# Attention scores from one stacked product: key parts on 128 rows, queries copied twice, raw weights placed in the low part's buffer

### What does this kernel compute?

```python
xn = rms_norm(h, mix_norm_g)
proj = xn @ w_in                       # the first 3*512 columns are qa, ka, va
qah = rms_norm(split_heads(qa, 8), qn_a)
kah = rms_norm(split_heads(ka, 8), kn_a)
# in chunked_relpos_attention, over the band of 9 chunks:
scores = jnp.einsum('bhcqd,bhckd->bhcqk', qc, kb).astype(jnp.float32) * (dh ** -0.5)
scores = scores + bias[None, :, None]
probs = jax.nn.softmax(scores, axis=-1)
out = jnp.einsum('bhcqk,bhckd->bhcqd', probs, vb)
```

### What was edited?

The keys of a head are kept as a rounded high part on rows 0 to 63 and a low part (the value less its rounding) on rows 64 to 127. The normalised queries and keys are written twice side by side, so that one turn puts them on both halves; the queries are rounded (`qH`), and their low part (`qL`) is kept too. A score is two `float32r` products over 128 rows. The turning takes four fills for each tile instead of two, and each is emptied by ScalarE and then by VectorE. The projection pieces move one head forward (Q whole at head 0), the splitting of x from head 6 to head 4. The raw weights of group A have 8 slots in the place of the low part, instead of 4 of their own.

```diff
 class Weights:
-        self.raw = sbuf(c.nc, st, f"{name}_raw", [P, slots, width]) if raw is None else raw
         self.h = sbuf(c.nc, st, f"{name}_wh", [P, KD, width], F32R)
+        place = c.nc.sbuf_base
         self.l = sbuf(c.nc, st, f"{name}_wl", [P, KD, width], F32R)
+        if raw is None:
+            assert slots == KD
+            raw = c.nc.alloc_sbuf_tensor_at(f"{name}_raw", [P, KD, width], F32, offset=place)
+        self.raw = raw
...
-        pj = Filled(c, "a_pj", 5, [KT], [Q, K, V_, QT])
+        pj = Filled(c, "a_pj", 7, [QT0, KT0, QT1, KT1])
...
-        PIECES = [(Q, 0), (Q, 1), K, (V_, 0), (V_, 1), QT, KT]
+        PIECES = [Q, K, (V_, 0), (V_, 1), QT0, KT0, QT1, KT1]
...
# ScalarE, take
-                    i = act.activation(qT[:, t % 2], tiles(PJ[:]), ACT.Copy, scale=gq8[:])
+                    i = act.activation(qH[:, group(f), :], tiles(PJ[:]), ACT.Copy, scale=gq8[:])
+                else:
+                    at = (t % KEEP) * P
+                    i = act.activation(kS[:, group(f), at:at + P], tiles(PJ[:]), ACT.Copy, scale=gk[:])
...
# TensorE, fill
-                    for p in range(NP):
-                        mm = pe.transpose(PJ[:, p * P:(p + 1) * P], qkn[:, f - QT, p * P:(p + 1) * P], ident[:])
+                    for p, h in enumerate(range(AH)[group(f)]):
+                        twice = qkn[:, i, h].rearrange("p s e -> p (s e)")
+                        mm = pe.transpose(PJ[:, p * P:(p + 1) * P], twice, ident[:])
...
# TensorE, scores
-                    mm = pe.matmul(S[n % 2][:, at * P:(at + length) * P], qT[r, t % 2, p, :],
-                                   kT[r, p, slot * P:(slot + length) * P], start=True, stop=True)
+                    out, keys = S[n % 2][:, at * P:(at + length) * P], kS[:, h, slot * P:(slot + length) * P]
+                    pe.matmul(out, qH[:, h, :], keys, start=True, stop=False, skip_group_check=True)
+                    mm = pe.matmul(out, qL[:, h, :], keys, start=False, stop=True, skip_group_check=True)
...
# VectorE, take
-                    dve.tensor_scalar(kT[:, :, slot * P:(slot + 1) * P], tiles(PJ[:]), gk[:], None, ALU.mult).then_inc(pj.lo, 1)
+                if f in QTS:
+                    pj.wait_hi(dve, t, f)
+                    dve.scalar_tensor_tensor(qL[:, group(f), :], tiles(PJ[:]), gq8[:], qH[:, group(f), :].bitcast(F32),
+                                             ALU.mult, ALU.subtract).then_inc(pj.lo, 1)
+                elif f in KTS:
+                    low = kS[64:128, group(f), at:at + P]
+                    pj.wait_hi(dve, t, f)
+                    dve.scalar_tensor_tensor(low, tiles(PJ[64:128]), gk[64:128], low.bitcast(F32),
+                                             ALU.mult, ALU.subtract).then_inc(pj.lo, 1)
...
# VectorE, head_norm (128 x 1024 out instead of 128 x 512)
-                dve.tensor_tensor(heads(qkn[:, i, :]), heads(qk[:, i, :]), wide(rh[:, i, :], HD), ALU.mult).then_inc(qkn_done, 1)
+                both = [P, AH, 2, HD]
+                dve.tensor_tensor(qkn[:, i], heads(qk[:, i, :]).unsqueeze(2).to_broadcast(both),
+                                  rh[:, i, :].unsqueeze(2).unsqueeze(3).to_broadcast(both), ALU.mult).then_inc(qkn_done, 1)
...
# VectorE, before the first tile
-            take(0, KT)
+            for f in range(QT0, KT1 + 1):
+                take(0, f)
```

More of the change, by code:

```diff
@@ L194, in phase_a @@
     with ExitStack() as st:
-        W = Weights(c, st, "a", rows(d["w_in"], KD)[:, :, 0:3 * AW], d["mix_norm_g"], 3 * AW, 4)
-        NP = AH // 2
+        W = Weights(c, st, "a", rows(d["w_in"], KD)[:, :, 0:3 * AW], d["mix_norm_g"], 3 * AW, KD)
+        HH = AH // 2
         t_ = lambda name, shape, dt=F32: sbuf(nc, st, "a_" + name, shape, dt)
-        kT, V = t_("kt", [P, NP, KEEP * P]), t_("v", [P, KEEP, AW])
+        kS, V = t_("ks", [P, AH, KEEP * P], F32R), t_("v", [P, KEEP, AW])
         bias, ext, rev = t_("bias", [P, AH, 2 * P]), t_("ext", [AH, EXT]), t_("rev", [AH, REL])
@@ L201, in phase_a @@
         xTh, xTl = t_("xth", [P, KD * P], F32R), t_("xtl", [P, KD * P], F32R)
-        qT = t_("qt", [P, 2, NP, P])
-        qk, qkn, sq = t_("qk", [P, 2, AW]), t_("qkn", [P, 2, AW]), t_("sq", [P, AW])
+        qH, qL = t_("qh", [P, AH, P], F32R), t_("ql", [P, AH, P], F32R)
+        qk, qkn, sq = t_("qk", [P, 2, AW]), t_("qkn", [P, 2, AH, 2, HD]), t_("sq", [P, AW])
         junk = t_("junk", [P, D], BF16)
@@ L215, in phase_a @@
         O, PJ = c.bank[0], c.bank[1]
-        Q, K, V_, QT, KT = range(5)
-        pj = Filled(c, "a_pj", 5, [KT], [Q, K, V_, QT])
+        Q, K, V_, QT0, KT0, QT1, KT1 = range(7)
+        QTS, KTS = (QT0, QT1), (KT0, KT1)
+        pj = Filled(c, "a_pj", 7, [QT0, KT0, QT1, KT1])
         s_ = lambda name: c.sem("a_" + name)
@@ L235, in nblk, with group @@
             return min(t, WIN - 1) + 1
-        PIECES = [(Q, 0), (Q, 1), K, (V_, 0), (V_, 1), QT, KT]
+        PIECES = [Q, K, (V_, 0), (V_, 1), QT0, KT0, QT1, KT1]
         def pieces(t, h):
-            return [(t + 1, PIECES[h])] if t + 1 < NT and h < len(PIECES) else []
+            return [(t + 1, PIECES[h])] if t + 1 < NT else []
+        def group(f):
+            j = f in (QT1, KT1)
+            return slice(HH * j, HH * j + HH)
         def whole(t, h):
-            return [(tile, f[0] if isinstance(f, tuple) else f) for tile, f in pieces(t, h) if f not in ((Q, 0), (V_, 0))]
+            return [(tile, f[0] if isinstance(f, tuple) else f) for tile, f in pieces(t, h) if f != (V_, 0)]
         @block.sync
@@ L343, in take @@
                     i = act.activation(V[:, t % KEEP, :], PJ[:], ACT.Copy, scale=rx[:, t:t + 1])
-                else:
-                    i = act.activation(qT[:, t % 2], tiles(PJ[:]), ACT.Copy, scale=gq8[:])
+                elif f in QTS:
+                    i = act.activation(qH[:, group(f), :], tiles(PJ[:]), ACT.Copy, scale=gq8[:])
+                else:
+                    at = (t % KEEP) * P
+                    i = act.activation(kS[:, group(f), at:at + P], tiles(PJ[:]), ACT.Copy, scale=gk[:])
                 i.then_inc(pj.hi, 1)
@@ L369, in _ @@
             act.wait_ge(gq8_set, 1)
-            for f in range(Q, KT):
+            for f in range(7):
                 take(0, f)
@@ L382, in _ @@
                         take(tile, f)
-                    if h == AH - 2 and t + 2 < NT:
+                    if h == 4 and t + 2 < NT:
                         split_x(t + 2)
@@ L404, in fill @@
                 else:
-                    pe.wait_ge(qkn_done, 2 * t + f - QT + 1)
-                    for p in range(NP):
-                        mm = pe.transpose(PJ[:, p * P:(p + 1) * P], qkn[:, f - QT, p * P:(p + 1) * P], ident[:])
+                    i = int(f in KTS)
+                    pe.wait_ge(qkn_done, 2 * t + i + 1)
+                    for p, h in enumerate(range(AH)[group(f)]):
+                        twice = qkn[:, i, h].rearrange("p s e -> p (s e)")
+                        mm = pe.transpose(PJ[:, p * P:(p + 1) * P], twice, ident[:])
                 if part != 0:
@@ L423, in scores @@
                 t, h = divmod(n, AH)
-                p, r = h // 2, slice(64 * (h % 2), 64 * (h % 2) + 64)
                 if h == 0:
-                    pj.wait_free(pe, t, KT)
+                    pj.wait_free(pe, t, KT0)
+                elif h == HH:
+                    pj.wait_free(pe, t, KT1)
                 if n >= 2:
@@ L454, in _ @@
             pe.wait_ge(const_in, CONSTS)
-            for f in range(5):
+            for f in range(7):
                 fill(0, f)
@@ L475, in take @@
             def take(t, f):
-                slot = t % KEEP
-                if f == KT:
-                    pj.wait_full(dve, t, f)
-                    dve.tensor_scalar(kT[:, :, slot * P:(slot + 1) * P], tiles(PJ[:]), gk[:], None, ALU.mult).then_inc(pj.lo, 1)
+                at = (t % KEEP) * P
+                if f in QTS:
[7 more added lines that the diff above has]
+                                             ALU.mult, ALU.subtract).then_inc(pj.lo, 1)
             def split_x(t):
@@ L544, in _ @@
                     if t + 1 < NT:
-                        if h == 2:
+                        if h == 1:
                             head_sums(t + 1, 0)
-                        elif h == 3:
+                        elif h == 2:
                             head_norm(t + 1, 0)
                             head_sums(t + 1, 1)
-                        elif h == 4:
+                        elif h == 3:
                             head_norm(t + 1, 1)
```

### Where does the old version spend its time?

How to read it: one execution, slowest core, us unless ns; L and a number is a source line. 1 busy time by engine, 2 the same in 40 slices (tenths; PEclk the granted TensorE clock), 3 DMA queues, 4 the chain that set the end, 5 groups by cost and what they waited for, 6 DMA issues and landing times.

```text
span 1412.1 us, 17987 instructions
## 1 busy us (share of the span) xinstructions
PE 1244.7 (88%) x6136; PEld 1016.4 (72%) x6136; DVE 846.0 (60%) x1063; ACT 708.0 (50%) x816; POOL 353.7 (25%) x374
## 2 busy tenths in 40 slices
PE   5899999996499999668992899999999999999993
PEld 3677777785378888557882688887777777777872
DVE  4233334433634444343557588888888888888871
ACT  4233444433532332131122677777776777777761
POOL 1221111110123334110223133333233333323320
PEclk9999999998699999679995899999999999999996
DMA  7111111001722221048323599999999999999971
GB/s 251 49 38 38 38 38 38 9 1 62 256 94 82 75 68 45 23 147 321 123 89 106 215 366 374 367 367 356 360 365 348 352 362 364 360 363 363 357 262 20
DMA packets 60801, 279.32 MB, mean 198 GB/s; under 512 B 15040, under 2 KB 16848, under 8 KB 36176
## 3 DMA queue, kind: packets, MB, share of 16 engines
q1 hardware_dynamic: 51024, 261.85, 49.6%
q0 software_dynamic: 9728, 16.82, 4.8%
HBM read 265.75 MB, written 29.65 MB: 209 GB/s over the span
## 4 chain that ended last, share of the span: by engine, by line
DMA 24%; PE 17%; DVE 7%; issue 4%; ACT 3%; POOL 0%; SPq 0%; DVEq 0%; POOLq 0%; ACTq 0%
DMA weights_raw<-w_gate_dram 22%; PE pair L98 5%; PE pair L99 5%; PE pair L100 5%; DVE expert_l L1614 4%; DVE e_xtl L1830 2%; ACT e_xth L1729 2%; PE pair L1351 1%; DMA o_m<-mix_dram 1%; PE bank L1386 1%; DMA e_xg<-hn_dram,e_ix 1%; PE pair L1775 1%; ACT expert_h L1610 0%; DMA row_dram<-o_pair,o_dest 0%; DMA e_ident<-ident_dram 0%
## 5 line engine op out<-in xcount | busy, mean ns | idle before, releaser
L1614 DVE TENSOR_TENSOR expert_l<-weights_raw,expert_h 128x2048 fp32r<-128x2048 f32 x192 | 429.0, 2285 | 25.4 <-ACT expert_h L1610 24.9
L1610 ACT ACTIVATE expert_h<-weights_raw 128x2048 fp32r<-128x2048 f32 x192 | 365.7, 1913 | 126.7 <-DMA weights_raw<-w_gate_dram 77.4
L98 PE MATMUL pair<-expert_h,e_xth 128*128 128x512 f32 x512 | 208.7, 408 | 20.5 <-DVE e_xtl L1830 20.5
L100 PE MATMUL pair<-expert_h,e_xtl 128*128 128x512 f32 x512 | 204.2, 399 | 0.0
L99 PE MATMUL pair<-expert_l,e_xth 128*128 128x512 f32 x512 | 203.9, 398 | 0.0
L98 PEld LDWEIGHTS pair<-expert_h,e_xth 128*128 128x128 f32 x512 | 97.5, 190 | 50.7 <-issue 24.7
L1705 POOL DMA_INDIRECT out_dram<-e_y,e_ix_y x32 | 96.3, 3009 | 143.8 <-ACT e_y L1739 143.8
L100 PEld LDWEIGHTS pair<-expert_h,e_xtl 128*128 128x128 f32 x512 | 97.2, 190 | 23.3
L99 PEld LDWEIGHTS pair<-expert_l,e_xth 128*128 128x128 f32 x512 | 97.5, 190 | 20.9
L98 PE MATMUL pair<-expert_h,e_hth 128*128 128x512 f32 x256 | 103.7, 405 | 7.6 <-DVE e_htl L1834 7.6
L98 PE MATMUL bank<-a_wh,a_xth 128*128 128x512 f32 x192 | 86.0, 448 | 17.8 <-DVE a_wl L183 15.9
(11 more groups left out here) (268 smaller groups left out, 2288.3 us busy)
## 6 DMA issues: line engine op xcount, KB each, us to landing
weights_raw<-w_gate_dram SPq DMA_DIRECT2D x64, 1024.0 KB, 12.5
weights_raw<-w_up_dram SPq DMA_DIRECT2D x64, 1024.0 KB, 12.9
weights_raw<-w_down_dram SPq DMA_DIRECT2D x64, 1024.0 KB, 13.1
a_raw<-w_in_dram SPq DMA_DIRECT2D x8, 768.0 KB, 5.5
weights_raw<-w_in_dram SPq DMA_DIRECT2D x8, 640.0 KB, 5.3
a_xt<-x_turned_dram SPq DMA_DIRECT2D x8, 512.0 KB, 3.8
a_x<-x_dram SPq DMA_DIRECT2D x8, 512.0 KB, 4.6
b_xt<-x_turned_dram SPq DMA_DIRECT2D x8, 512.0 KB, 3.4
```

The source lines that it names most:

```text
L98: pe.matmul(out, ah, bh, start=first, stop=False, skip_group_check=True)
L100: return pe.matmul(out, al, bh, start=False, stop=last, skip_group_check=True)
L1610: act.activation(self.part(self.h, j), self.part(self.raw, j), ACT.Copy).then_inc(self.hi[j], 1)
L1614: eng.tensor_tensor(self.part(self.l, j), self.part(self.raw, j), self.part(self.h, j).bitcast(F32), ALU.subtract).then_inc(self.lo[j], 1)
```

### What were the times without the change?

| what | value |
|---|---|
| median of 3 runs | 1410.4 us (1409.41 to 1412.25) |
| the profiled execution's own time / its span | 1413.9 us / 1412.1 us |
| TensorE busy over the span | 1244.7 us (88%) |
| VectorE / ScalarE / GpSimd busy | 846.0 / 708.0 / 353.7 us |
| mean granted TensorE clock | 0.936 of full speed |
| 140 to 210 us: TensorE busy, granted clock | 68.18 of 70 us, 1.00 |
| 210 to 280 us: TensorE busy, granted clock | 68.63 of 70 us, 1.00 |
| 140 to 210 us: VectorE / ScalarE busy | 25.62 / 28.27 us |

### What was expected?

TensorE was taken to bound phase A, but a new loop in heads 4 to 7 to give back the scores' saving; with 6 us at the start, about 12 us slower: 1422 us, range 1403 to 1438.

### Faster or slower?

Run time went up by 0.91%.

The changed kernel takes 1423.4 us (median of 5 runs, 1420.18 to 1429.45) where the kernel before took 1412.25 us beside it. The ratio is 1.0091, with a 95% interval of 1.0065 to 1.0117: 12.9 us slower (1412.25 x 0.0091). The profiled execution has a span of 1425.4 us against 1412.1 us, 13.3 us more.

A forecast was written before the change was run, and what follows sets the result against it.

The forecast's parts named there:

- TensorE bounds phase A: Phase A, middle tiles: TensorE busy 68 of each 70 us, so each saving or stall there moves the end.
- The scores save 0.6 us in a full head: Scores of 32 full heads: about 0.7 us instead of 1.34 us each, less in small tiles, about 24 us in all.
- The case in which narrow ones cost several times as much: Scores: 128-column products cost several times more per column, so almost nothing is saved; near 1432 us, no chance of its own.
- The start costs about 6 us: Before the first tile's scores: four fills, each emptied by ScalarE then VectorE, replace two emptied once; about 6 us.
- The loop is about 4.1 us a head: Heads 4 to 7: VectorE and ScalarE steps follow one another, about 4.1 us a head against 3.5 us before.
- full tiles come out even or 1 us worse: Full tiles: gains in heads 0 to 3 given back in heads 4 to 7; about even or 1 us worse each.
- small ones 1 to 4 us worse: Small tiles: little to save on scores, so the loop makes them lose 1 to 4 us each.
- the last gains 2 us: Last tile: without projection pieces, it gains about 2 us.
- More slots for the raw weights gain under 1 us: Weights' splitting: more slots gain under 1 us.
- The rival: Phase A: two score buffers hide the loop, TensorE stays the bound, 1399 us; faster by over 0.2% had chance 0.2.
- 24 us saved: Scores over all tiles: 0.6 us in each of 32 full heads, less in small tiles, about 24 us in all.
- 7 us of added turns: Turning of queries and keys: 64 more turns at a quarter of 0.60 us, overlapped, about 7 us.

### Why was the prediction right, and where it was not?

The main cause of the 12.9 us is that each half tile's turned queries and keys are now emptied from one PSUM bank by ScalarE and then by VectorE. In the four heads that turn, this closes a loop: VectorE's low part, bias, mask and maximum of the next head, its exponential, ScalarE's rounding, VectorE's low part again, 3.86 us a head in the trace where TensorE has 2.91 us of work. With ScalarE's rounding put ahead of the exponential in those heads and nothing else changed, turning heads of the seventh tile (tile 6, counted from 0) came 2.91 us apart and the kernel took 0.9990 of the time before instead of 1.0091, 14.3 us less. With the first tile's four turns in separate banks besides, it was 0.9939, another 7.2 us: that is the price of the start. The move of the projection pieces and the doubled normalisation were not tried alone.

- *TensorE bounds phase A, so every stall there moves the end.* Right for the kernel before (TensorE busy for 41.71 of 42.5 us in tile 4), and it is what made the new waits cost.
- *The scores save 0.6 us in a full head, if narrow rounded products run at the wide ones' rate.* Right: four products take 0.72 us from their start to the next work instead of 1.28 us, and the interval of a head with half a projection went from 5.8 to 5.1 us. The case in which narrow ones cost several times as much, priced at 1432 us, did not occur.
- *The start costs about 6 us.* Measured 7.0 us to the first exponential. With separate banks it was back at 51.2 us; in time that was worth 4.5 us with overlapping intervals, and 7.2 us once the loop was cut.
- *The loop is about 4.1 us a head; full tiles come out even or 1 us worse, small ones 1 to 4 us worse, the last gains 2 us.* The loop is 3.86 us. Tiles 4 and 6 changed by +0.1 and -0.2 us, but tile 5 by +3.3 us, outside what was named; tiles 0 and 1 by +2.7 us each, tiles 2 and 3 by +0.7 and +0.8 us (under the 1 us named), and the last gained 1.9 us. Tile 0's loss is not the loop's: with ScalarE's rounding first it took 32.9 us, no less than the 32.2 us of the changed kernel, against 29.5 us before.
- *More slots for the raw weights gain under 1 us.* Alone they gave a ratio of 0.9991 (0.9977 to 1.0005), not separable from nothing.
- *The rival: the loop is hidden by the two score buffers, and 1399 us results.* It fell as a forecast: the two buffers did not hide the loop. With loop and start both mended the kernel took 1400.13 us, but that this is near 1399 us is luck: without the start's 6 us the rival's own terms (24 us saved, 7 us of added turns) come to 17 us, and the measured gain is 8.6 us. Even then tile 0 is 3.4 us longer than before and tile 4 only 0.3 us shorter.

The step that was missing is the granted clock: the sum held no term for it. From 40 to 335 us the clock stood at its lower level for 17 us before and for 55 us in the changed kernel; with ScalarE's rounding first it was 41 us. The one place where its price can be read apart is tile 5, with tile 4's work, which took 46.0 us instead of 42.6 us when the clock stood at 0.50 for 10 us after a wait. That is 3.4 us of this profiled execution; with only the start changed the same tile took 43.1 us, so this fall does not come in every execution. In the other tiles loop and clock go together, and how much of the 14.3 us is each was not separated. That the forecast of 1422 us met 1423.4 us so closely is therefore luck in part: its small tiles alone were given 4 to 16 us together, and the start (7.0 us) and tile 5 took more than their terms.

The clock also upset an expectation. With the second product left out everywhere, 5 to 9 us should have gone, and 1.3 us did by the ratio over all five runs. Two of the five, at 1425.4 and 1425.64 us, had mean clocks of 0.911 and 0.912, and in the profiled one the last tile ran at a clock of 0.50 with 3.9 us a head; the other three took 1414.92 to 1419.69 us. With the product put back in the last tile alone the clock there stayed at 1.00, and the time was 6.9 us lower, with intervals that touch.

By the Trainium skill, page "TensorE: Matmul & The Clock Gate", section "Part 1: The HAM clock gate (the "warmup" mystery)", the half rate is the default state and activity releases the engine from it. The trace agrees in that the changed kernel's clock stands at 0.50 from 240.0 to 250.3 us and at 1.00 on either side, and that this fall follows 2.50 us in which TensorE was busy for 1.03 us.

### What carries over to other kernels?

When the emptying of a buffer is given a second engine, walk each engine's program order around once and add up the loop: an engine that puts the emptying behind its main-line work can tie two independent chains into one, and one reordered instruction undoes it. A product made cheaper on the bounding engine pays only in those stages where nothing else has become the bound, so price it stage by stage. Before the first tile nothing overlaps, and banks that are needed later are free: use them there. Read the granted clock of each stretch before believing a small gain or loss; less work on TensorE can come with a slower stage, and one profile may show a fall that the other executions of the same kernel do not have.

### What did the runs show of the hardware?

- Rounded products over 128 columns run at the wide ones' rate: in the changed kernel four of them with their weight loads (two of 512, two of 128 columns) take 0.72 us; the second wide one starts at 321.13 us, the two narrow ones at 321.36 and 321.42 us and the next work at 321.53 us, so 512 columns take 0.23 us and 128 columns 0.06 to 0.11 us.
- Less TensorE work came with a slower stage: with one product for each run of keys the last tile had a clock of 0.50 and 3.9 us a head in the profiled execution, with two products 1.00 and 2.4 to 2.8 us. Of five runs with one product two had a mean clock of 0.911 to 0.912, of ten with two products in the last tile none was under 0.918.
- After a stretch with waits (TensorE busy for 1.03 of 2.50 us) the clock fell at 240.0 us and stayed at 0.50 until about 250.3 us, with TensorE busy throughout.
- In the stretch from 29 to 36 us the clock column reads 1.00 in the kernel before while its products start 0.43 us apart; with the column at 1.00 later they start 0.23 to 0.24 us apart. The changed kernel's start 0.43 us apart at 59.37 us, where the column reads 0.50. So TensorE ran at its lower rate there without its showing in the column.
- VectorE wrote the low part over the raw weights that it read, at 1.82 us for 128 x 1536 elements, as it did into a place of its own (1.81 to 1.82 us).
